# A seventh home for expert matrices, and hidden rows turned by VectorE instead of TensorE

## The chip, the cores and the metric

The kernel runs on one core of a Trainium2 chip. The metric is the device time of one execution in microseconds (us); lower is better. Everything is float32.

## What is computed

Two transformer blocks over 512 tokens of width 1024. The first is differential attention followed by a mixture of experts; the second mixes neighbourhood attention with a Fourier mixer. The change touches the experts, and one small step of the second block. The experts, cut to what matters:

```python
logit_g = xt @ w_group + b_group            # 4 groups; the best one is taken
top_v, top_i = lax.top_k(softmax(logit_e), 2)   # 2 of the 4 experts of that group
h = silu(x @ w_gate[e]) * (x @ w_up[e])     # 1024 -> 512, 16 experts e
y += combine[:, e] * (h @ w_down[e])        # 512 -> 1024
```

In the second block the attention output is divided by its row sums (the softmax denominators) and multiplied by a gate.

## The kernel before, in words

**Sets and quads.** Each token goes to two experts. The picked rows are laid out in 12 sets of 128 rows (four tiles of 32 rows, one expert each), and an expert owns three tiles. Four experts (a quad) fill three sets a, b, c. There are four quads. Each set needs three products: gate, up and down. In a product four tiles of 32 columns of TensorE work side by side, each with its own expert's matrix, 64 matmul records per product.

**Matrices.** Each of the 16 experts has a gate, an up and a down matrix of 2 MB, 48 in all, which SyncE loads in one order, `order`, sorted by `moe_load` (L195). Load i goes to slot i % 6 of `ring`, beginning at ring slots 4, 5, 0, 1, 2, 3. Its DMA is issued (L780 to L797, the issue itself is L698) only when the last product that reads load i - 6 has filled its bank: `used` names that product, which for rank r of a quad is that of set min(r, 2). SyncE issues in this fixed order and waits in it, so a load whose slot is late holds back all loads behind it. Set p of a quad reads ranks 4p/3 to (4p+3)/3: a reads 0 and 1, b reads 1 and 2, c reads 2 and 3. The products wait for their matrices with `landed`.

**The first loads.** `FIRST_LOADS` (L191) puts gate 0, up 0, gate 1, gate 2, gate 3, up 1 first; the loads behind them are up 2, up 3 (loads 6 and 7), down 0 to 3 (8 to 11), and then 12 for each quad: gates, ups, downs. Load 3 is issued last of the first six, when `cv_products` has read ring slot 1.

**Order of the work.** `moe_steps` (L157) writes it out by hand and all engines follow it. The first quad is gate a, up a, gate b, gate c, (picks), up b, hid a, up c, hid b, down a, last_T, hid c, down b, down c; later quads have their three gates first. Gate and up products share two PSUM banks in turn (`mm`), so each product needs the one two before it to be drained: ScalarE drains gates with Silu into `sg`, VectorE drains ups with one multiplication (L2325) into `hid`. `hid` steps are four TensorE transposes per set (L1190, recorded at L885), copied by ScalarE to `hidT` (L1685). `down` (L1196) reads `hidT`; its output is copied and stored to `y_d` by ScalarE's queue.

**Rows of x.** GpSimd gathers a set's rows from DRAM into one of two buffers `xg` with four indirect DMAs (L2718). VectorE turns them in 32x32 blocks and multiplies them by a gain (`x_turn`, L2284: L2300 and L2304). VectorE's order in the first quad: set 0, set 1, up a's multiplication, set 2, picks, up b's.

**Homes.** `buf_c` (2 MB) holds the normed rows `xs2` until they are stored to `xq_d`, then `sg`, `hidT` and `hid`.

**Second block.** Per column block m (four of them), `diag` on VectorE takes the reciprocal of the row sums (L2569) and multiplies it into an identity of 128x1024 (L2572); `spread` on TensorE (L1444) multiplies ones by it, two products of 64 output rows and 512 columns.

Of the kernel before, what the change touches and what calls it, by code (L numbers as in the profile page):

```python
# [63 lines left out]
W_IN, W_OUT, W_MOE = 0, (6, 9), 10  # L64
# [115 lines left out]
def x_set_in(m, s):  # L180


    return s + 1 if m == 0 and s < PASSES - 1 else None
# [12 lines left out]
FIRST_LOADS = [(0, 0), (1, 0), (0, 1), (0, 2), (0, 3), (1, 1)]  # L196


def moe_load(q, m, r):
    return W_MOE + (FIRST_LOADS.index((m, r)) if (q, m, r) < (1, 0, 0) and (m, r) in FIRST_LOADS else 12 * q + 4 * m + r)  # L200

# [72 lines left out]
def build(nc, ctx, A, out):  # L274
# [114 lines left out]
    rden_diag = o_sb[:].rearrange("p (h g n) -> p h g n", h=2, g=4)  # L389
# [111 lines left out]
    for name, m in moe_steps():  # L501
        if name in ("gate", "up"):
            book("mm", name, m)
        elif name == "hid":
            book("tp", "hid", m)
# [41 lines left out]
    slot_of, loads = {}, [10, 9, 9, 10, 9, 9]  # L547
# [5 lines left out]
    def buf(c, n):  # L553
        return bufs[c][n % 2]
# [52 lines left out]
    w_landed = [sem(f"w_landed{i}") for i in range(SLOTS)]  # L607
# [22 lines left out]
    ids_zeroed, ids_stored = sem("ids_zeroed"), sem("ids_stored")  # L630
    x_turned, x_ready, xq_stored = sem("x_turned"), sem("x_ready"), sem("xq_stored")
# [51 lines left out]
    u_ready = sem("u_ready")  # L683

# [10 lines left out]
    def _(sp):  # L695
# [84 lines left out]
        for i in [0, 1, 4, 2, 5, 3, *range(SLOTS, len(order))]:  # L780
# [91 lines left out]
    def _(pe):  # L872
        mm, transpose = nc.tensor.matmul, nc.tensor.transpose

        def landed(i, more=0):

            others = 1 if i >= SLOTS and i % SLOTS in (1, 2) else 0
            pe.wait_ge(w_landed[i % SLOTS], more * 16 + 16 * (i // SLOTS + 1 - others))
# [294 lines left out]
        def gate_or_up(m, s):  # L1173
# [6 lines left out]
            for q, r in (tiles[0], tiles[3]):  # L1180
                landed(moe_load(q, m, r))
            for k in range(KD):
                for j, (q, r) in enumerate(tiles):
                    rows = slice(SUB * j, SUB * (j + 1))
                    last = mm(buf("mm", n)[rows, :], x_part[:, j, k, :], slot(moe_load(q, m, r))[:, k, :],  # L1185
                              start=(k == 0), stop=(k == KD - 1))
            fill(last, "mm", n)

        def hid_transposes(s):
            drained(pe, "mm", turn["mm", "up", s])  # L1190
            n = turn["tp", "hid", s]
            claim(pe, "tp", n)
            transposes(n, [hid[:, s % 2, g * P:(g + 1) * P] for g in range(FC)])

        def down(s):
            n = turn["sc", "down", s]  # L1196
            claim(pe, "sc", n)
            drained(pe, "tp", turn["tp", "hid", s])
            tiles = [moe_tile(s, j) for j in range(4)]
            for q, r in (tiles[0], tiles[3]):  # L1200
                landed(moe_load(q, 2, r))
            for m in range(2):
                for f in range(FC):
                    for j, (q, r) in enumerate(tiles):
                        rows = slice(SUB * j, SUB * (j + 1))
                        last = mm(buf("sc", n)[rows, m, :], hidT[:, s % 3, f * P + SUB * j:f * P + SUB * (j + 1)],  # L1206
                                  slot(moe_load(q, 2, r), FC)[:, f, m * CH:(m + 1) * CH],
# [3 lines left out]
        for name, s in moe_steps():  # L1211
# [4 lines left out]
            elif name == "hid":  # L1216
                hid_transposes(s)
# [14 lines left out]
        with pe.If(spills > 0):  # L1232
            for s in (SETS - 2, SETS - 1):
                drained(pe, "tp", turn["tp", "hid", s])
                drained(pe, "sc", turn["sc", "down", s])
            pe.sem_inc(spill_pe, 1)
            with pe.Fori(0, SPILL) as o:
                with pe.If(spills > o):
# [14 lines left out]
                    for g in range(FC):  # L1253
                        last = transpose(TP[0][:, g * P:(g + 1) * P], hid[:, 0, g * P:(g + 1) * P], ident[:])
# [3 lines left out]
                    for m in range(2):  # L1258
                        for f in range(FC):
                            last = mm(SC[1][:, m, :], hidT[:, 0, f * P:(f + 1) * P],  # L1260
# [101 lines left out]
        for s in range(MIXER_STEPS):  # L1362
            for name, m in mixer_steps(s):
# [80 lines left out]
                elif name == "spread":  # L1444
# [37 lines left out]
    def _(act):  # L1482
# [191 lines left out]
        for name, s in moe_steps():  # L1674
            if name == "gate":
# [4 lines left out]
                ins = S.activation(sg[:, s % 3, :], buf("mm", n), ACT.Silu)  # L1680
                drain(ins, "mm", n)
            elif name == "hid":
                n = turn["tp", "hid", s]
                filled(act, "tp", n)
                drain(S.copy(hidT[:, s % 3, :], buf("tp", n)), "tp", n)  # L1685
# [9 lines left out]
        with act.If(spills > 0):  # L1695
# [3 lines left out]
            with act.Fori(0, SPILL) as o:  # L1699
                with act.If(spills > o):  # L1700
                    act.wait_ge(spill_pe, 4 * o + 3)
                    S.activation(sg[:, 0, :], SC[0][:, 0, :], ACT.Silu).then_inc(spill_act, 1)
                    act.wait_ge(spill_pe, 4 * o + 4)
                    S.copy(hidT[:, 0, :], TP[0]).then_inc(spill_act, 1)
# [144 lines left out]
    def _(dve):  # L1849
# [461 lines left out]
        for name, s in moe_steps():  # L2311
            if name == "x":
                x_turn(s)
            elif name == "gate" and x_set_in(0, s) is not None:
                x_turn(x_set_in(0, s))
# [3 lines left out]
            elif name == "up":  # L2319
# [10 lines left out]
        with dve.If(spills > 0):  # L2330
            with dve.Fori(0, SPILL) as o:
                with dve.If(spills > o):
# [8 lines left out]
                    V.tensor_tensor(hid[:, 0, :].rearrange("p (k q) -> p q k", k=FC), by_row(sg[:, 0, :]),  # L2341
# [202 lines left out]
        for s in range(MIXER_STEPS):  # L2544
            for name, m in mixer_steps(s):
# [82 lines left out]
    def _(pool):  # L2628
# [115 lines left out]
        pool.wait_ge(y_stored[1], 16 * (SETS // 2 - 1))  # L2744
        def gather_rows(t):
# [122 lines left out]
```

## Time and profile before

| | us |
|---|---|
| median of 3 runs | 901.18 (900.95 to 901.24) |
| the profiled execution, its own time | 901.18 |
| its span, first to last instruction | 899.4 |
| TensorE busy | 887.7 (99%) |
| VectorE busy | 386.4 |
| ScalarE busy | 213.6 |
| GpSimd busy | 172.2 |
| moved by DMA | 184.28 MB, of which the expert stage (331 to 600 us) 108.40 MB at 403 GB/s |

Times in the profile count from the span's first instruction; the time of an execution is 1.8 us more than the span. L12 is line 12 of the kernel before. Matmul ends are modelled and overlap by about 0.08 us, so the distance between two starts is the cost of what lies between.

### The profile page before, as it was taken

To read this page: it belongs to the slowest core of one execution; us is meant where nothing else is said; L and a number is where in the kernel's file an instruction comes from. 1 tells how busy PE (TensorE), PEld (TensorE's weight loads), DVE (VectorE), ACT (ScalarE), POOL (GpSimd) and SP (SyncE) were. 2 spreads that over 40 slices of the span, in tenths; PEclk is the share of its full clock that TensorE was granted. 3 is DMA by queue.
4 is the path that set the end of the run, shared out by engine and by line. 5 is a ranking of instruction groups with operands and counts; after the bars stand their busy time and mean duration, and the time that the engine had idled before them with its cause. 6 is when DMAs were issued, how large, how long until landed. Compare 5 with 4: busy or idle time off the path is not lost.

```text
span 899.4 us, 13457 instructions
## 1 busy us (share of the span) xinstructions
PE 887.7 (99%) x5562; PEld 502.7 (56%) x5562; DVE 386.4 (43%) x814; ACT 213.6 (24%) x468; POOL 172.2 (19%) x160
## 2 busy tenths in 40 slices
PE   9999999999999989999999999999999999999998
PEld 5588875455565543333333333344688888866553
DVE  2764543357764346310310310048635542354456
ACT  2211213345544310010110110115201111643420
POOL 3212220000002044140230200033201303191000
PEclk9999999999999999999999999999999999999999
DMA  9945559124010738999999999961382102700002
GB/s 329 326 113 188 188 181 391 60 94 188 1 47 9 271 125 331 405 413 429 423 420 428 420 430 426 401 239 47 110 163 96 51 24 68 249 11 1 2 1 93
DMA packets 54830, 184.28 MB, mean 205 GB/s; under 512 B 15049, under 2 KB 15717, under 8 KB 48497
## 3 DMA queue, kind: packets, MB, share of 16 engines
q1 hardware_dynamic: 46368, 162.41, 48.0%
q0 software_dynamic: 4912, 14.18, 4.3%
q10 hardware_dynamic: 3488, 6.82, 2.0%
q8 instruction: 45, 0.74, 0.3%
q14 instruction: 17, 0.13, 0.0%
HBM read 168.70 MB, written 16.79 MB: 206 GB/s over the span
## 4 chain that ended last, share of the span: by engine, by line
PE 90%; DVE 3%; DMA 2%; ACT 2%; POOL 1%; issue 1%; SPq 0%; DVEq 0%; ACTq 0%; POOLq 0%
PE psum L981 20%; PE psum L1185 18%; PE psum L1206 9%; PE psum L1083 6%; PE psum L885 6%; PE psum L1031 4%; PE psum L1008 4%; PE psum L1457 3%; PE psum L1337 2%; PE psum L1299 2%; PE psum L1045 2%; PE psum L1062 2%; PE psum L1406 2%; PE psum L1110 2%; PE psum L944 1%
## 5 line engine op out<-in xcount | busy, mean ns | idle before, releaser
L1185 PE MATMUL psum<-ring,buf_a 128*32 128x512 f32 x1536 | 166.4, 592 | 1.6 <-issue 1.6
L1185 PEld LDWEIGHTS psum<-ring,buf_a 128*32 128x32 f32 x1536 | 51.6, 110 | 112.8 <-issue 112.8
L1206 PE MATMUL psum<-ring,buf_c 128*32 128x512 f32 x768 | 84.1, 593 | 0.0
L2718 POOL DMA_INDIRECT buf_b<-xq_d,o_sb x48 | 52.6, 1096 | 157.5 <-DVE buf_a L2300 125.1
L2649 POOL TENSOR_TENSOR qk_st<-qk_st,half 128x8 f32<-128x8 f32 x26 | 43.6, 1677 | 160.2 <-DVE qk_st L2384 74.5
L2325 DVE TENSOR_TENSOR buf_c<-buf_c,psum 128x512 f32<-128x512 f32 x12 | 13.1, 1093 | 141.0 <-PE psum L1185 141.0
L981 PE MATMUL psum<-ring,buf_a 128*128 128x256 f32 x320 | 70.9, 380 | 0.0
L981 PE MATMUL psum<-ring,buf_b 128*128 128x256 f32 x288 | 64.8, 380 | 0.0
L981 PEld LDWEIGHTS psum<-ring,buf_a 128*128 128x128 f32 x320 | 60.1, 190 | 8.2 <-issue 0.4
L1948 DVE TENSOR_TENSOR s_buf<-s_buf,psum 128x512 f32<-128x512 f32 x52 | 35.3, 685 | 61.2 <-PE psum L981 58.7
L981 PEld LDWEIGHTS psum<-ring,buf_b 128*128 128x128 f32 x288 | 53.9, 190 | 7.5 <-issue 0.6
L1083 PE MATMUL psum<-ring,buf_b 128*128 128x512 f32 x128 | 57.9, 592 | 0.0
L1206 PEld LDWEIGHTS psum<-ring,buf_c 128*32 128x32 f32 x768 | 24.1, 110 | 54.0 <-issue 54.0
L1031 PE MATMUL psum<-ring,buf_b 128*128 128x512 f32 x96 | 43.9, 595 | 0.2 <-ACT buf_a L1500 0.2
L1008 PE MATMUL psum<-ring,buf_b 128*128 128x512 f32 x96 | 43.0, 595 | 0.9 <-DMA ring<-in_da_w_in 0.8
L1598 ACT ACTIVATE s_buf<-s_buf,nmx 128x128 f32<-128x128 f32 (+3 forms) x64 | 35.1, 550 | 30.7 <-DVE nmx L2100 30.7
L2300 DVE STREAM_TRANSPOSE buf_a<-buf_b 128x1024 f32<-128x1024 f32 x11 | 22.8, 2074 | 39.9 <-DMA buf_b<-xq_d,o_sb 39.9
L2100 DVE CUSTOM_DVE_ANT_0 s_buf<-psum,g_x 128x128 f32<-128x128 f32 (+3 forms) x64 | 27.6, 488 | 27.0 <-PE psum L1045 26.9
L1083 PEld LDWEIGHTS psum<-ring,buf_b 128*128 128x128 f32 x128 | 22.9, 190 | 22.0 <-issue 22.0
L1923 DVE TENSOR_TENSOR ring<-ring 128x1024 f32<-128x1024 f32 x23 | 27.9, 1220 | 10.5 <-PE psum L981 10.4
L2649 POOL TENSOR_TENSOR o_st<-o_st,half 128x8 f32<-128x8 f32 x4 | 6.6, 1641 | 129.4 <-DVE o_st L2127 129.4
L885 PEld LDWEIGHTS psum<-ident,pd 128*128 128x128 f32 x184 | 21.2, 140 | 14.9 <-issue 11.0
(319 smaller groups left out, 1229.9 us busy)
## 6 DMA issues: line engine op xcount, KB each, us to landing
ring<-in_moe_w_gate SPq DMA_DIRECT2D x16, 2048.0 KB, 13.7
ring<-in_moe_w_up SPq DMA_DIRECT2D x16, 2048.0 KB, 14.8
ring<-in_moe_w_down SPq DMA_DIRECT2D x16, 2048.0 KB, 13.9
ring<-in_w_in SPq DMA_DIRECT2D x7, 2048.0 KB, 12.5
ring<-in_w_ada SPq DMA_DIRECT2D x6, 2048.0 KB, 9.8
ring<-in_da_w_in SPq DMA_DIRECT2D x5, 2048.0 KB, 14.4
y_d<-ring POOLq DMA_DIRECT2D x1, 5632.0 KB, 22.0
y_d<-buf_b ACTq DMA_DIRECT2D x11, 512.0 KB, 11.5
```

The lines of the kernel that those rows point to most:

```text
L885: last = transpose(buf("tp", n)[:, g * P:(g + 1) * P], block_in, ident[:])
L981: last = mm(out_bank[:, a * 256:(a + 1) * 256], still, moving, start=(k == 0), stop=(k == KD // 2 - 1))
L1008: last = mm(buf("mm", n), hT[:, k, t * P:(t + 1) * P], slot(W_IN + c)[:, k, :], start=(k == 0), stop=(k == KD - 1))
L1031: last = mm(buf("mm", n), hT[:, k, t * P:(t + 1) * P], slot(W_IN + c)[:, k, :], start=(k == 0), stop=(k == KD - 1))
L1083: last = mm(buf("mm", n), oT[:, k, t * P:(t + 1) * P], slot(W_OUT[c])[:, k, :], start=(k == 0), stop=(k == KD - 1))
L1185: last = mm(buf("mm", n)[rows, :], x_part[:, j, k, :], slot(moe_load(q, m, r))[:, k, :], start=(k == 0), stop=(k == KD - 1))
L1206: last = mm(buf("sc", n)[rows, m, :], hidT[:, s % 3, f * P + SUB * j:f * P + SUB * (j + 1)], slot(moe_load(q, 2, r), FC)[:, f, m * CH:(m + ...
L1598: last = S.activation(sc, sc, ACT.Exp, bias=nmx[:, m % 2, c:c + 1], scale=-1.0, accum_out=den[:, m % 2, c:c + 1])
L1923: V.tensor_tensor(w[f"T{n}"], w[left], w[right], op).then_inc(t_ready[f], 1)
L1948: V.tensor_tensor(two(part[out]) if dst is None else dst, two(part[left]), two(bank(f, j, step)), ALU.add).then_inc(sum_done[f], 1)
L2649: G.tensor_tensor(dst, src, half[:, 0:width], ALU.pow).then_inc(signal, 1)
L2718: pool.indirect_dma_start(out=xg[:, s % 2, j * 256:(j + 1) * 256], out_offset=None, in_=xn_quarters, in_offset=bass.IndirectOffsetOnAxis(a ...
```

## The change

It gives the expert loads a seventh home, `buf_c`, so that load i waits for the reader of load i - 7; `sg`, `hidT` and `hid` move out of `buf_c` into `buf_d`, `s_buf` and `pT`. In the order of loads gate 2 and up 2 change places: gate 2 becomes load 6 (in `buf_c`, issued once the normed rows are stored) and up 2 becomes load 3 (in ring slot 1). VectorE's multiplication becomes 16 instructions on 32x128 each, which write the four row tiles' pieces so that one 32x32 block transpose of 128x512 yields `hidT`; the TensorE transposes and ScalarE's copies go. Set 2's rows are turned ahead of up a's multiplication. In the second block the reciprocals are used, broadcast over 64 columns, as TensorE's weights against the identity.

```diff
+MOE_HOMES = [4, 5, 0, 1, 2, 3, SLOTS]
+LANDED_BEFORE = [2, 1, 1, 2, 1, 1, 0]
...
-        todo += [("up", b), ("hid", a), ("up", c)]
-        todo += [("hid", b), ("down", a)]
+        todo += [("up", b), ("up", c), ("down", a)]
         if q == 0:
             todo.append(("last_T", 0))
-        todo += [("hid", c), ("down", b)]
+        todo.append(("down", b))
...
-FIRST_LOADS = [(0, 0), (1, 0), (0, 1), (0, 2), (0, 3), (1, 1)]
+FIRST_LOADS = [(0, 0), (1, 0), (0, 1), (1, 2), (0, 3), (1, 1), (0, 2)]
...
-    sg = buf_c[:, 0:1536].rearrange("p (b f) -> p b f", b=3)
-    hidT = buf_c[:, 1536:3072].rearrange("p (b f) -> p b f", b=3)
-    hid = buf_c[:, 3072:4096].rearrange("p (b f) -> p b f", b=2)
+    sg = [buf_d[:, 1024:1536], buf_d[:, 1536:2048], s_buf[:, 1, 0, :]]
+    hidT = [s_buf[:, 1, 1, :], s_buf[:, 0, 0, :], s_buf[:, 0, 1, :]]
+    hid = [pT[:, 0, :], pT[:, 1, :]]
...
+    def moe_home(i):
+
+        home = MOE_HOMES[i % len(MOE_HOMES)]
+        return home, 16 * (LANDED_BEFORE[home] + i // len(MOE_HOMES) + 1)
...
-        for i in [0, 1, 4, 2, 5, 3, *range(SLOTS, len(order))]:
+        for i in [0, 1, 4, 2, 5, 6, 3, *range(len(MOE_HOMES), len(order))]:
...
+            elif i == 6:
+                store_rows(TT - 1)
+                for b in range(2):
+                    filled(sp, "tp", turn["tp", "xT2_last", b])
+                sp.wait_ge(xq_stored, TT * 16)
             elif i == 3:
-                store_rows(TT - 1)
                 filled(sp, "sc", turn["sc", "cv"])
...
             else:
-                used(*order[i - SLOTS])
-            load(moe_load(q, m, r), matrix(m, 4 * q + r), FC if m == 2 else KD)
+                used(*order[i - len(MOE_HOMES)])
+            home, _ = moe_home(i)
+            sp.dma_start(moe_weights(i, FC if m == 2 else KD), matrix(m, 4 * q + r)).then_inc(w_landed[home], 16)
...
-        def hid_transposes(s):
...
-            drained(pe, "tp", turn["tp", "hid", s])
+            pe.wait_ge(hid_turned, s + 1)
...
                 elif name == "spread":
...
-                    for hh in range(2):
-                        last = mm(buf("tp", n)[hh * DH:(hh + 1) * DH, :], ones[:, 0:DH],
-                                  o_sb[:, hh * 512:(hh + 1) * 512], start=True, stop=True)
+                    for g in range(4):
+                        for hh in range(2):
+                            last = mm(buf("tp", n)[hh * DH:(hh + 1) * DH, g * P:(g + 1) * P],
+                                      rden[:, m % 2, 2 * g + hh:2 * g + hh + 1].to_broadcast([P, DH]), ident[:], start=True, stop=True)
...
+                if s == 2:
+                    act.wait_ge(last_ready, 2 * TT)
+                ins = S.activation(sg[s % 3], buf("mm", n), ACT.Silu)
...
-            elif name == "gate" and x_set_in(0, s) is not None:
-                x_turn(x_set_in(0, s))
+            elif name == "gate" and s == 0:
+                x_turn(1)
+                x_turn(2)
...
-                if s >= 2:
-                    filled(dve, "tp", turn["tp", "hid", s - 2])
-                drain(V.tensor_tensor(hid[:, s % 2, :].rearrange("p (k q) -> p q k", k=FC), by_row(sg[:, s % 3, :]),
-                                      by_row(buf("mm", n)), ALU.mult), "mm", n)
+                for j in range(4):
+                    rows = slice(SUB * j, SUB * (j + 1))
+                    for to in range(4):
+                        columns = slice(to * P, (to + 1) * P)
+                        last = V.tensor_tensor(
+                            hid[s % 2][SUB * to:SUB * (to + 1), j * P:(j + 1) * P].rearrange("p (k a) -> p k a", k=FC),
+                            sg[s % 3][rows, columns].rearrange("p (a k) -> p k a", k=FC),
+                            buf("mm", n)[rows, columns].rearrange("p (a k) -> p k a", k=FC), ALU.mult)
+                drain(last, "mm", n)
+                drained(dve, "mm", n)
+                if s >= 3:
+                    filled(dve, "sc", turn["sc", "down", s - 3])
+                V.transpose(hidT[s % 3], hid[s % 2]).then_inc(hid_turned, 1)
...
-                    link(V.reciprocal(rden[:, m % 2, :], rden[:, m % 2, :]))
-                    if m > 0:
-                        dve.wait_ge(mix_ready, m)
-                    V.tensor_tensor(rden_diag, ident[:].unsqueeze(1).unsqueeze(1).to_broadcast([P, 2, 4, P]),
-                                    rden[:, m % 2, :].rearrange("p (g h) -> p h g", h=2).unsqueeze(3).to_broadcast([P, 2, 4, P]),
-                                    ALU.mult).then_inc(rden_ready, 1)
+                    V.reciprocal(rden[:, m % 2, :], rden[:, m % 2, :]).then_inc(rden_ready, 1)
...
+        pool.wait_ge(hid_turned, SETS)
         def gather_rows(t):
```

## Rows read from the trace of the kernel before

**Rows 1.** The page: busy time of each engine, then granted clock and GB/s by slice

```profile
PE 887.7 (99%) x5562; PEld 502.7 (56%) x5562; DVE 386.4 (43%) x814; ACT 213.6 (24%) x468; POOL 172.2 (19%) x160
...
PEclk9999999999999999999999999999999999999999
GB/s 329 326 113 188 188 181 391 60 94 188 1 47 9 271 125 331 405 413 429 423 420 428 420 430 426 401 239 47 110 163 96 51 24 68 249 11 1 2 1 93
```

**Rows 2.** The page: the chain that ended last, by line

```profile
PE psum L981 20%; PE psum L1185 18%; PE psum L1206 9%; PE psum L1083 6%; PE psum L885 6%; PE psum L1031 4%; PE psum L1008 4%; PE psum L1457 3%; PE psum L1337 2%; PE psum L1299 2%; PE psum L1045 2%; PE psum L1062 2%; PE psum L1406 2%; PE psum L1110 2%; PE psum L944 1%
```

**Rows 3.** Timeline of TensorE, expert stage: start, us, engine line op, count, idle before

```profile
331.67 34.54 PE L1185 MATMUL psum<-ring,buf_a 128*32 128x512 f32 x320 [1.57 <-issue]
...
373.73 0.66 PE L885 MATMUL psum<-ident,buf_c 128*128 128x128 f32 x4
...
381.32 2.05 PE L1226 MATMUL psum<-ident,pd 128*128 128x128 f32 x16
...
397.50 34.52 PE L1185 MATMUL psum<-ring,buf_a 128*32 128x512 f32 x320
...
525.44 34.52 PE L1185 MATMUL psum<-ring,buf_a 128*32 128x512 f32 x320
...
589.53 3.70 PE L1299 MATMUL psum<-ring,buf_d 128*128 128x512 f32 x8
```

**Rows 4.** Windows: us, busy time per engine, granted clock, DMA share, GB/s

```profile
361.00:373.00 12.00, 12.00 (x116) 3.98 (x109) 1.09 (x1) 0.59 (x1) 0.00 (x0) 1.00 0.98 412
377.00:545.00 168.00, 168.00 (x1552) 52.84 (x1548) 33.59 (x23) 18.48 (x25) 31.74 (x28) 1.00 1.01 423
```

**Rows 5.** Expert loads issued in 338 to 353 us, their issues and time to landing

```profile
L698 SPq DMA_DIRECT2D ring<-in_moe_w_up x2: 328/330/332, 338.8 to 345.7; - x2
...
DMA to landing us min/median/max: 8.4/8.9/9.5
```

**Rows 6.** The same view of load 10, the first quad's third down matrix

```profile
L698 SPq DMA_DIRECT2D ring<-in_moe_w_down x1: 432/432/432, 359.8 to 359.8; - x1
...
DMA to landing us min/median/max: 12.1/12.1/12.1
```

**Rows 7.** The same view of load 11, the first quad's fourth down matrix

```profile
L698 SPq DMA_DIRECT2D ring<-in_moe_w_down x1: 328/328/328, 366.3 to 366.3; - x1
...
DMA to landing us min/median/max: 11.4/11.4/11.4
```

**Rows 8.** The same view of load 41, the last quad's second up matrix

```profile
L698 SPq DMA_DIRECT2D ring<-in_moe_w_up x1: 444/444/444, 526.1 to 526.1; - x1
...
DMA to landing us min/median/max: 19.2/19.2/19.2
```

**Rows 9.** Timeline of VectorE, first expert sets

```profile
338.57 2.07 DVE L2300 STREAM_TRANSPOSE buf_a<-buf_b 128x1024 f32<-128x1024 f32 x1 [7.01 <-DMA buf_b<-xq_d,o_sb]
340.67 1.23 DVE L2304 TENSOR_TENSOR buf_a<-buf_a,gain 128x1024 f32<-128x1024 f32 x1
```

**Rows 10.** Timeline of GpSimd: the gathers around set 2's last one

```profile
332.82 1.00 POOL L2718 DMA_INDIRECT buf_b<-xq_d,o_sb  x1 [0.30 <-issue]
...
338.03 1.00 POOL L2718 DMA_INDIRECT buf_b<-xq_d,o_sb  x1 [0.30 <-issue]
```

**Rows 11.** Groups of VectorE by form: busy us, mean ns of one, idle before

```profile
L1948 DVE TENSOR_TENSOR s_buf<-s_buf,psum 128x512 f32<-128x512 f32 x52 | 35.3, 685 | 61.2 <-PE psum L981 58.7 <-issue 1.8
...
L2325 DVE TENSOR_TENSOR buf_c<-buf_c,psum 128x512 f32<-128x512 f32 x12 | 13.1, 1093 | 141.0 <-PE psum L1185 141.0
...
L2280 DVE TENSOR_SCALAR pd<-s_buf,slot_f,weight 128x128 f32<-128x128 f32 x8 | 2.1, 342 | 0.0
...
L2223 DVE TENSOR_TENSOR s_buf<-picks,r_a 128x128 f32<-128x128 f32 x1 | 0.3, 293 | 0.0
```

**Rows 12.** Spread products of the second block: instructions, and what their engine waited for

```profile
L1449 PE MATMUL psum<-o_sb,ones x16: 592/618/643, 791.6 to 867.9; 128*64 128x512 f32 x16
...
  DVE o_sb L2572: 2.0, 4
```

More of the change, by code:

```diff
@@ L177, in moe_steps @@
     return todo
-def x_set_in(m, s):
-    return s + 1 if m == 0 and s < PASSES - 1 else None
 SUB_SETS = 4 * SETS
@@ L193, in moe_tile @@
     return q, (4 * p + j) // PASSES
-FIRST_LOADS = [(0, 0), (1, 0), (0, 1), (0, 2), (0, 3), (1, 1)]
+FIRST_LOADS = [(0, 0), (1, 0), (0, 1), (1, 2), (0, 3), (1, 1), (0, 2)]
 def moe_load(q, m, r):
-    return W_MOE + (FIRST_LOADS.index((m, r)) if (q, m, r) < (1, 0, 0) and (m, r) in FIRST_LOADS else 12 * q + 4 * m + r)
+    return FIRST_LOADS.index((m, r)) if (q, m, r) < (1, 0, 0) and (m, r) in FIRST_LOADS else 12 * q + 4 * m + r
 PROJ2 = ([("ck", t) for t in range(CT)]
@@ L544, in build @@
     sc_out = count["sc"]
-    slot_of, loads = {}, [10, 9, 9, 10, 9, 9]
+    slot_of, loads = {}, [9, 8, 8, 9, 8, 8]
     for name, i in (("k", 4), ("v", 5), ("q", 0), ("f_in", 4), ("na_gate", 5), ("f_gate", 0),
@@ L606, in build @@
     early_loaded, late_loaded = sem("early_loaded"), sem("late_loaded")
-    w_landed = [sem(f"w_landed{i}") for i in range(SLOTS)]
+    w_landed = [sem(f"w_landed{i}") for i in range(SLOTS + 1)]
     pool_consts = sem("pool_consts")
@@ L683, in build, with moe_weights @@
     u_ready = sem("u_ready")
+    def moe_home(i):
+        home = MOE_HOMES[i % len(MOE_HOMES)]
+        return home, 16 * (LANDED_BEFORE[home] + i // len(MOE_HOMES) + 1)
+    def moe_weights(i, k):
+        home, _ = moe_home(i)
+        w = ring[:, home, :] if home < SLOTS else buf_c[:]
+        return w.rearrange("p (k n) -> p k n", k=k)
     def spill_count(eng):
@@ L795, in _ @@
             else:
-                used(*order[i - SLOTS])
-            load(moe_load(q, m, r), matrix(m, 4 * q + r), FC if m == 2 else KD)
+                used(*order[i - len(MOE_HOMES)])
+            home, _ = moe_home(i)
+            sp.dma_start(moe_weights(i, FC if m == 2 else KD), matrix(m, 4 * q + r)).then_inc(w_landed[home], 16)
             if i == 2:
@@ L873, in _, with landed, landed_matrix @@
         mm, transpose = nc.tensor.matmul, nc.tensor.transpose
-        def landed(i, more=0):
-            others = 1 if i >= SLOTS and i % SLOTS in (1, 2) else 0
-            pe.wait_ge(w_landed[i % SLOTS], more * 16 + 16 * (i // SLOTS + 1 - others))
+        def landed(i):
+            pe.wait_ge(w_landed[i % SLOTS], 16 * (i // SLOTS + 1))
+        def landed_matrix(i):
+            home, landings = moe_home(i)
+            pe.wait_ge(w_landed[home], landings)
         def slot(i, k=KD):
@@ L1184, in gate_or_up @@
                     rows = slice(SUB * j, SUB * (j + 1))
-                    last = mm(buf("mm", n)[rows, :], x_part[:, j, k, :], slot(moe_load(q, m, r))[:, k, :],
+                    last = mm(buf("mm", n)[rows, :], x_part[:, j, k, :], moe_weights(moe_load(q, m, r), KD)[:, k, :],
                               start=(k == 0), stop=(k == KD - 1))
             fill(last, "mm", n)
-        def hid_transposes(s):
[L1190 to L1193, printed above, removed]
         def down(s):
@@ L1205, in down @@
                         rows = slice(SUB * j, SUB * (j + 1))
-                        last = mm(buf("sc", n)[rows, m, :], hidT[:, s % 3, f * P + SUB * j:f * P + SUB * (j + 1)],
-                                  slot(moe_load(q, 2, r), FC)[:, f, m * CH:(m + 1) * CH],
+                        last = mm(buf("sc", n)[rows, m, :], hidT[s % 3][:, (FC * j + f) * SUB:(FC * j + f + 1) * SUB],
+                                  moe_weights(moe_load(q, 2, r), FC)[:, f, m * CH:(m + 1) * CH],
                                   start=(f == 0), stop=(f == FC - 1))
@@ L1233, in _ @@
             for s in (SETS - 2, SETS - 1):
-                drained(pe, "tp", turn["tp", "hid", s])
                 drained(pe, "sc", turn["sc", "down", s])
@@ L1253, in _ @@
                     for g in range(FC):
-                        last = transpose(TP[0][:, g * P:(g + 1) * P], hid[:, 0, g * P:(g + 1) * P], ident[:])
+                        last = transpose(TP[0][:, g * P:(g + 1) * P], hid[0][:, g * P:(g + 1) * P], ident[:])
                     last.then_inc(spill_pe, 1)
@@ L1259, in _ @@
                         for f in range(FC):
-                            last = mm(SC[1][:, m, :], hidT[:, 0, f * P:(f + 1) * P],
+                            last = mm(SC[1][:, m, :], hidT[0][:, f * P:(f + 1) * P],
                                       ring[:, 1, f * D + m * CH:f * D + (m + 1) * CH], start=(f == 0), stop=(f == FC - 1))
@@ L1701, in _ @@
                     act.wait_ge(spill_pe, 4 * o + 3)
-                    S.activation(sg[:, 0, :], SC[0][:, 0, :], ACT.Silu).then_inc(spill_act, 1)
+                    S.activation(sg[0], SC[0][:, 0, :], ACT.Silu).then_inc(spill_act, 1)
                     act.wait_ge(spill_pe, 4 * o + 4)
-                    S.copy(hidT[:, 0, :], TP[0]).then_inc(spill_act, 1)
+                    S.copy(hidT[0], TP[0]).then_inc(spill_act, 1)
                     act.wait_ge(spill_pe, 4 * o + 5)
@@ L2340, in _ @@
                     dve.wait_ge(spill_act, 3 * o + 2)
-                    V.tensor_tensor(hid[:, 0, :].rearrange("p (k q) -> p q k", k=FC), by_row(sg[:, 0, :]),
+                    V.tensor_tensor(hid[0].rearrange("p (k q) -> p q k", k=FC), by_row(sg[0]),
                                     by_row(SC[0][:, 1, :]), ALU.mult).then_inc(spill_dve, 1)
```

17 lines of the change are left out of this document (4 added, 13 removed).

## The prediction

> **What bounds the kernel now.** I read the page first: TensorE is busy 887.7 of 899.4 us at full granted clock [rows 1]. The chain of waits says the same: nearly all of it is TensorE products, and the expert products, L1185 and L1206, are 27% of the span [rows 2]. By that view alone every microsecond taken off TensorE is a microsecond gained. So I read next what else is full while those products run. The GB/s by slice stand at 405 to 430 through the expert stage [rows 1], and the windows give a DMA share of 0.98 for 361 to 373 us and of 1.01, at 423 GB/s, for 377 to 545 us [rows 4]. So TensorE and DMA are both full there, and the question is which one has slack. A quad repeats every (525.44 - 397.50) / 2 = 63.97 us [rows 3]; at 423 GB/s that moves 27.1 MB. A quad's matrices are 12 x 2.097 = 25.2 MB, and its three gathered sets of rows and three output stores are six blocks of 0.52 MB, 3.1 MB, together 28.3 MB, or 66.9 us. DMA is the slower by some 3 us per quad, and the loads made ahead in the first quad pay for it.
>
> How much of that lead is left at the end, the landing of load 41 tells (the last quad's second up matrix, which up a needs). It is issued at 526.1 and takes 19.2 us: it lands at 545.3 [rows 8]. Up a can start when the three gates are done: 34.52 / 5 = 6.90 us a product, 525.44 + 3 x 6.90 = 546.1 [rows 3]. Slack: 0.8 us. The lead is used up just at the end.
>
> **What the change takes off TensorE.** Without the three groups of hid transposes a quad is 9 x 6.90 = 62.1 us instead of 63.97 [rows 3], so 1.87 x 4 = 7.5 us go. With 0.8 us of slack this counts only if load 41 comes some 7 us earlier. ScalarE's 12 copies go too; it sat idle for long before each of its steps, so they are worth nothing.
>
> **What it does to the loads.** All follows from who releases which home, so I write out the new order. Sorted, the loads are 0 gate 0, 1 up 0, 2 gate 1, 3 up 2, 4 gate 3, 5 up 1, 6 gate 2, 7 up 3, 8 to 11 down 0 to 3, then as before. Gate 2 comes early, in time when DMA is nearly idle; up 2 takes its place in the issue after the cv products. Then load i waits for the reader of load i - 7: up 3 for gate a, down 0 for up a, down 1 for gate b. Load 10, down 2, waits for load 3, which is now up 2, and its reader is up c, the last of the first quad's six gate and up products. Before, load 10 waited for load 4, read by gate c, and went out at 359.8 us, load 11 at 366.3 [rows 6, 7]. SyncE issues in order, so loads 11 to 14 stand behind load 10, though their homes are long free.
>
> When does up c end? Before, its hid transposes follow at 373.73 [rows 3]. One group of 0.58 us ahead of it goes, so 373.2, plus what VectorE costs the first quad. There gate c needs the bank of up a drained, at 331.67 + 3 x 6.90 = 352.4. VectorE now turns set 2 ahead of that. Set 1's turning and gain take it to 340.67 + 1.23 = 341.9 [rows 9]. Set 2's last gather is issued at 338.03; set 1's was issued at 332.82 and its turning could start at 338.57, so 5.7 us later [rows 9, 10], which gives set 2 at 343.8 at the latest and the 341.9 above at the earliest; I take 343. With 2.07 + 1.23 [rows 9] VectorE is free at 346.3.
>
> Then come 16 instructions of 32x128. None like them is in the trace. A contiguous 128x512 takes 685 ns and a 128x128 one 293 ns, so 1.02 ns an element and 0.16 us fixed; the strided one takes 1093 ns, so 1.82 ns an element [rows 11]. One of the new ones reads with a stride: 0.16 + 128 x 1.82 ns = 0.39 us. Lower bound: back-to-back instructions overlap, as the eight of L2280, which fill 2.1 us at 342 ns each [rows 11], so 0.08 less, 16 x 0.31 = 5.0 us. Upper bound: no overlap and 0.1 us of start each, 16 x 0.49 = 7.8. I take no overlap, 16 x 0.39 = 6.3 us, since the one that is nearest to it in work is the strided row. The Trainium skill, VectorE: DVE Perf Modes, section Two Vector instructions with no wait between them, says that an instruction whose output starts in another group of 32 partitions than the last one's waits until all earlier ones are finished; by it all 16 would stand alone, 6.3 us, and by the overlap of the row 5.0; no row here shows such an instruction.
>
> So up a's bank is free at 352.6, 0.2 us late, at the bounds 0 to 2.5 us late; with the waits between engines I take 0.8 us. Up c ends at 374.0. In the later quads up c needs up a's bank one product after up a's end: 6.3 against 6.90 us, hidden at my value, 0.9 us a quad at the upper bound. The block transposes of 128x512 (half of 2.07, about 1.1 us a set) and the new order before down are covered by the two products that lie between; without that cover they would cost 1.1 us each. The picks delay the Silu of gate c, which has until up c claims its bank, 14 us.
>
> **The sum.** A load alone lands 8.4 to 9.5 us after its issue, 8.9 in the middle [rows 5]. Load 10 goes out at 374.1 and lands at 383.0, against 359.8 + 12.1 = 371.9 before [rows 6]: 11.1 us late. DMA was full in 361 to 373 [rows 4] and now runs dry there. Loads 11 to 14 are issued at once behind it; at full rate a matrix takes 2.097 / 0.428 = 4.9 us (0.428 is the rate of the fullest slices [rows 1]), load 11 lands at 387.9 against 366.3 + 11.4 = 377.7 [rows 7]: 10.2 us late. From there to load 41 DMA never rested before [rows 4], and the same 30 matrices, gathers and stores are still to be moved, so nothing is caught up: load 41 lands at 545.3 + 10.2 = 555.5. The seventh home helps no more, since the homes were never what a saturated stream waited for. TensorE has by then waited for matrices several times, and the transposes saved have gone into these waits. Behind load 41 there are six products, 6 x 6.90 = 41.4: the expert stage ends at 596.9, against 589.53 [rows 3]. That is +7.4 us.
>
> **The second block.** Before, TensorE and its weight loads sat idle for the L2572 product 2.0 us in 4 places [rows 12], some of it beside running matmuls; the reciprocal alone is ready 1.2 us sooner. The spread has the same columns in all: 4 records of 512 become 16 of 128, two side by side. I take -0.5 us, between 0 and -2.0. What follows the expert stage is only moved. Sum: +6.9 us. The profiled execution took 901.18, which is the median too, so 901.2 + 6.9 = 908.1 us.
>
> **Rivals.**
> *TensorE sets the end after all, faster.* If the loads kept their lead (the release of load 10 as early as before, or a deeper queue that moves more than 428 GB/s), the whole 7.5 + 0.5 us count: 893.2. For it speaks a 99% busy TensorE; against it the full DMA windows and 0.8 us of slack. 10%.
> *The shift is partly recovered, about no change.* If DMA's full share hides waste that an early backlog removes, 7 of the 10.2 us come back, and the end is near 901. Against it: 425 to 430 GB/s in slice after slice. 9%.
> *Worse, a VectorE-bound product.* If the 16 instructions take over 6.90 us, each up c waits, and the last quad's comes behind load 41, where nothing absorbs it. At 0.7 us each (twice the row of 128x128 and more) 11.2 us: up c waits 4.3 us, down c for its turning some 4 more, about 8 us beyond the forecast: 916. It decides from 0.43 us an instruction. 6%.
> *Worse, the clock.* TensorE will stand still for several us at some loads. In this trace its granted clock is full everywhere [rows 1] and its longest idle in the stage is 1.57 us [rows 3], so what a longer one does is not seen. Six products at half clock would be 41.4 us more at worst; but the early waits are followed by others for DMA, which absorb a slow product, and the last ones before load 41 are 1 to 3 us long. One product at half clock behind load 41: +6.9, so 915. The Trainium skill, TensorE: Matmul & The Clock Gate, section Why this matters for your kernels, warns of idle gaps between bursts that bring the clock back to 1.2 GHz; no row here shows one. The case has 5%.
>
> **How the numbers follow.** The forecast has 70%, its own range 904 to 911.5 (load time alone 8.4 to 9.5, bank wait 0 to 2.5, second block 0 to -2, some traffic moved into the dry stretch -2). A measurement of this kernel can tell 0.2%, 1.8 us. Faster 11%: the first rival and a little of the second. Same 8%. Slower 81%. The range leaves out the first rival and most of the two worst: 900.5 to 913.
>
> **What would show it.** Right: a gap in SyncE's issues of loads to about 374 us, five at once then, a low DMA share in 361 to 374; TensorE idle for DMA at the second quad's gate a and up a; load 41 near 555; no L885 between expert products; 16 multiplications in 5.0 to 7.8 us. Wrong: load 10 issued before 370 us, or no wait of L1185 for a DMA.

## The result, and the profile after

The changed kernel takes 907.4 us (907.15 to 908.11, 4 runs) against 901.07 us of the kernel before on the same chip: ratio 1.0069, 95% interval 1.0055 to 1.0082. It is 6.3 us slower. The profiled execution has a span of 905.6 us, 6.2 more than before.

The page first: engine times, granted clock and GB/s by slice, and the chain of waits by engine.

```profile
PE 884.6 (98%) x5562; PEld 512.0 (57%) x5562; DVE 450.7 (50%) x1002; ACT 206.7 (23%) x456; POOL 170.8 (19%) x160
...
PEclk9999999999999999989999999999999999999999
GB/s 326 325 112 187 186 194 393 41 94 186 1 47 29 313 171 315 184 423 424 426 421 423 428 427 426 408 318 48 81 160 93 84 24 59 214 54 1 1 1 93
...
PE 82%; DMA 10%; DVE 3%; ACT 2%; POOL 1%; issue 1%; SPq 0%; DVEq 0%; ACTq 0%; POOLq 0%
```

TensorE is busy 3 us less and the span is 6 us longer. The last row shows the shares of the chain. In the kernel before the same row was:

```profile
PE 90%; DVE 3%; DMA 2%; ACT 2%; POOL 1%; issue 1%; SPq 0%; DVEq 0%; ACTq 0%; POOLq 0%
```

DMA has gone from 2% to 10%, TensorE from 90% to 82%. The 17th number of the GB/s (about 362 to 385 us) has fallen from 405 to 184 [rows 1], and in the clock the next slice, the 18th (385 to 408 us), now reads 8.

What TensorE waited for from 325 to 615 us, which is the expert stage and the start of the second block (us in total, times, longest):

```profile
PE psum L1198 <- DMA buf_c<-in_moe_w_gate: 4.5, 1, 4.5
PE psum L1198 <- DMA ring<-in_moe_w_up: 3.3, 1, 3.3
...
PE psum L1198 <- DMA buf_c<-in_moe_w_up: 1.2, 1, 1.2
PE psum L898 <- DVE buf_a L2382: 0.5, 1, 0.5
PE psum L1198 <- DMA ring<-in_moe_w_gate: 0.2, 1, 0.2
```

The same view of the kernel before, 325 to 610 us, has one row, the wait ahead of the stage:

```profile
PE psum L1185 <- issue: 1.6, 1, 1.6
```

So no expert product waited for a DMA before. Now four waits, two on `buf_c` and two on the ring, sum to 9.2 us. The row of L898 is a new wait of 0.5 us in the second block. Where the waits for matrices come from shows in SyncE's timeline (start, us to the last issue of the group):

```profile
345.81 28.48 SPq L806 DMA_DIRECT2D ring<-in_moe_w_down  x4
374.33 0.44 SPq L806 DMA_DIRECT2D ring<-in_moe_w_gate  x1
374.82 0.68 SPq L806 DMA_DIRECT2D buf_c<-in_moe_w_gate  x1
375.54 5.14 SPq L806 DMA_DIRECT2D ring<-in_moe_w_gate  x2
```

The first row is four issues from 345.8 to 374.3 us: up a's and gate b's releases let loads 8 and 9 out, then nothing goes until up c is done (load 10 goes at 373.5), and then five go within some 2 us. Where DMA stood meanwhile, by windows (columns as in [rows 4]):

```profile
361.00:373.50 12.50, 12.50 (x120) 3.78 (x116) 6.56 (x17) 0.09 (x1) 0.00 (x0) 1.00 0.00 1
377.00:545.00 168.00, 160.05 (x1448) 56.22 (x1444) 74.16 (x130) 13.88 (x17) 31.68 (x28) 0.97 1.01 424
```

Its share is 0.00 for 361 to 373.5 us, where it was 0.98, and 1.01 from then on, as before. So the hole is never filled. Here are load 10 and load 41, each with its time to landing:

```profile
L806 SPq DMA_DIRECT2D ring<-in_moe_w_down x1: 328/328/328, 373.5 to 373.5; - x1
DMA to landing us min/median/max: 7.8/7.8/7.8
```

```profile
L806 SPq DMA_DIRECT2D buf_c<-in_moe_w_up x1: 327/327/327, 532.5 to 532.5; - x1
DMA to landing us min/median/max: 21.6/21.6/21.6
```

Load 10 lands at 373.5 + 7.8 = 381.3 (before 371.9 [rows 6]), load 41 at 532.5 + 21.6 = 554.1 (before 545.3 [rows 8]): 9.4 and 8.8 us late. TensorE's timeline shows where the stage begins and where it ends:

```profile
331.82 14.36 PE L1198 MATMUL psum<-ring,buf_a 128*32 128x512 f32 x130 [1.56 <-issue]
...
400.61 1.07 PE L1198 MATMUL psum<-ring,buf_a 128*32 128x512 f32 x3 [4.46 <-DMA buf_c<-in_moe_w_gate]
...
595.57 3.70 PE L1303 MATMUL psum<-ring,buf_d 128*128 128x512 f32 x8
```

The second row is the second quad's gate a: 4.46 us of waiting for the matrix in `buf_c`. The last is the first product of the second block, at 595.57 instead of 589.53 [rows 3]: +6.0 us. VectorE's timeline in the first quad:

```profile
345.06 1.22 DVE L2307 TENSOR_TENSOR buf_a<-buf_a,gain 128x1024 f32<-128x1024 f32 x1
346.20 6.37 DVE L2331 TENSOR_TENSOR pT<-buf_d,psum 32x128 f32<-32x128 f32 x16
352.60 0.71 DVE L2339 STREAM_TRANSPOSE s_buf<-pT 128x512 f32<-128x512 f32 x1
...
366.70 6.40 DVE L2331 TENSOR_TENSOR pT<-buf_d,psum 32x128 f32<-32x128 f32 x16 [6.30 <-PE psum L1198]
...
373.88 6.39 DVE L2331 TENSOR_TENSOR pT<-s_buf,psum 32x128 f32<-32x128 f32 x16
```

The 16 products take 6.37 us and the block transpose 0.71; set 2 is ready at 346.3 and up a's bank is drained at 352.6. The last two rows are up b and up c: they start 7.18 us apart, so one set costs VectorE a little more than the 6.9 us that a product costs TensorE.

### The profile page after: what moved, and what is told of

It is laid out like the page before. It is cut to its first block, busy times and chain, and to the rows that moved or that the text cites. A ratio compares the mean times of both kernels' runs of the same rounds, so it can differ in the third digit from the quotient of the medians.

```text
span 905.6 us, 13630 instructions
## 1 busy us (share of the span) xinstructions
PE 884.6 (98%) x5562; PEld 512.0 (57%) x5562; DVE 450.7 (50%) x1002; ACT 206.7 (23%) x456; POOL 170.8 (19%) x160
## 4 chain that ended last, share of the span: by engine, by line
PE 82%; DMA 10%; DVE 3%; ACT 2%; POOL 1%; issue 1%; SPq 0%; DVEq 0%; ACTq 0%; POOLq 0%
PE psum L994 20%; PE psum L1198 14%; PE psum L1213 6%; PE psum L1096 6%; PE psum L898 5%; PE psum L1044 4%; PE psum L1021 4%; DMA buf_c<-in_moe_w_gate 3%; PE psum L1462 3%; DMA ring<-in_moe_w_up 3%; DMA buf_c<-in_moe_w_up 2%; PE psum L1341 2%; PE psum L1303 2%; PE psum L1058 2%; PE psum L1075 2%; PE psum L1410 2%
## 5 line engine op out<-in xcount | busy, mean ns | idle before, releaser
L1198 PE MATMUL psum<-ring,buf_a 128*32 128x512 f32 x1344 | 170.3, 604 | 10.7 <-DMA buf_c<-in_moe_w_gate 4.5
L1198 PEld LDWEIGHTS psum<-ring,buf_a 128*32 128x32 f32 x1344 | 55.8, 112 | 108.6 <-issue 106.8
L2331 DVE TENSOR_TENSOR pT<-buf_d,psum 32x128 f32<-32x128 f32 x128 | 49.3, 385 | 83.6 <-PE psum L1198 81.9
L1213 PE MATMUL psum<-ring,s_buf 128*32 128x512 f32 x672 | 83.4, 592 | 0.0
L1213 PEld LDWEIGHTS psum<-ring,s_buf 128*32 128x32 f32 x672 | 27.4, 110 | 44.2 <-issue 44.1
L1198 PE MATMUL psum<-buf_c,buf_a 128*32 128x512 f32 x192 | 51.2, 605 | 0.0
L1675 ACT COPY buf_b<-psum 128x1024 f32<-128x1024 f32 x11 | 11.1, 1012 | 148.3 <-PE psum L1213 148.3
## 6 DMA issues: line engine op xcount, KB each, us to landing
ring<-in_moe_w_gate SPq DMA_DIRECT2D x13, 2048.0 KB, 20.6
```

Source lines behind the costliest of these rows:

```text
L1198: last = mm(buf("mm", n)[rows, :], x_part[:, j, k, :], moe_weights(moe_load(q, m, r), KD)[:, k, :], start=(k == 0), stop=(k == KD - 1))
L1213: last = mm(buf("sc", n)[rows, m, :], hidT[s % 3][:, (FC * j + f) * SUB:(FC * j + f + 1) * SUB], moe_weights(moe_load(q, 2, r), FC)[:, f, ...
L2331: last = V.tensor_tensor(hid[s % 2][SUB * to:SUB * (to + 1), j * P:(j + 1) * P].rearrange("p (k a) -> p k a", k=FC), sg[s % 3][rows, colum ...
```

## The experiments

All were timed beside runs of the kernel before on the same chip (901.0 to 901.15 us).

**e1: the two matrices exchanged back.** One line of the changed kernel.

```diff
-FIRST_LOADS = [(0, 0), (1, 0), (0, 1), (1, 2), (0, 3), (1, 1), (0, 2)]
+FIRST_LOADS = [(0, 0), (1, 0), (0, 1), (0, 2), (0, 3), (1, 1), (1, 2)]
```

> The changed kernel with gate 2 and up 2 exchanged back in the order of loads (up 2 is load 6, in buf_c; gate 2 is load 3). Theory (DMA stream set back because load 10 waits for up c): load 10 goes out at gate c's end, near 360 us, DMA stays full, the stream is one matrix (4.9 us) ahead of the kernel before, load 41 lands near 541 instead of 554, which is within 1 us of the time at which TensorE without transposes wants it; the expert stage ends near 583, so about 7 us below the kernel before, 893.5 to 896. Rival (the products of 32x128 or the other new waits make the change slow): still 903 or more, since they are untouched. Rival (seven homes or DMA into buf_c are slow in themselves): 901 or more.

Measured 894.61 us, ratio 0.9936 (0.9922 to 0.9949), within the expected range. The whole loss came from which matrix stands in position 3. SyncE's timeline, TensorE's waits in the expert stage and load 41:

```profile
345.46 14.96 SPq L806 DMA_DIRECT2D ring<-in_moe_w_down  x4
```

```profile
PE psum L1198 <- DMA buf_c<-in_moe_w_up: 0.2, 1, 0.2
PE psum L1198 <- DVE pT L2331: 0.2, 1, 0.2
```

```profile
L806 SPq DMA_DIRECT2D buf_c<-in_moe_w_up x1: 328/328/328, 519.7 to 519.7; - x1
...
DMA to landing us min/median/max: 20.6/20.6/20.6
```

The four issues that took 28.48 us take 14.96. Load 41 lands at 519.7 + 20.6 = 540.3, which is 5.0 us, one matrix, earlier than in the kernel before. DMA costs TensorE 0.2 us in the stage, and the second block begins at 581.79. This kernel beats both.

**e2: six homes.** The changed kernel with VectorE's turning and the old homes and order of loads.

```diff
-MOE_HOMES = [4, 5, 0, 1, 2, 3, SLOTS]
+MOE_HOMES = [4, 5, 0, 1, 2, 3]
-FIRST_LOADS = [(0, 0), (1, 0), (0, 1), (1, 2), (0, 3), (1, 1), (0, 2)]
+FIRST_LOADS = [(0, 0), (1, 0), (0, 1), (0, 2), (0, 3), (1, 1)]
-        for i in [0, 1, 4, 2, 5, 6, 3, *range(len(MOE_HOMES), len(order))]:
+        for i in [0, 1, 4, 2, 5, 3, *range(len(MOE_HOMES), len(order))]:
-            elif i == 6:
-                store_rows(TT - 1)
...
             elif i == 3:
+                store_rows(TT - 1)
-    slot_of, loads = {}, [9, 8, 8, 9, 8, 8]
+    slot_of, loads = {}, [10, 9, 9, 10, 9, 9]
```

> The changed kernel with six homes and the old order of loads: VectorE turns the hidden rows, no transposes on TensorE, nothing gained for the loads. Theory: loads 10 to 47 land as in the kernel before, load 41 near 545, and behind it six products of 6.9 us: expert stage ends near 586.7 instead of 589.5, and 0.5 us from the second block: 897.5 to 898.5. Rival (TensorE sets the end): the whole 7.5 us of transposes are gained, 893. Rival (VectorE's 16 products cost time): 901 or more.

Measured 899.63 us, ratio 0.9985 (0.9976 to 0.9994). Of 7.5 us taken off TensorE 1.4 reach the end. TensorE's waits in the stage:

```profile
PE psum L1194 <- DMA ring<-in_moe_w_up: 2.7, 2, 2.0
PE psum L1194 <- DMA ring<-in_moe_w_gate: 1.5, 1, 1.5
...
PE psum L1194 <- DVE pT L2327: 0.7, 1, 0.7
...
PE psum L1209 <- DMA ring<-in_moe_w_down: 0.3, 1, 0.3
```

Most of the saved time has become waits for loads, 4.5 us; another 0.7 us is the wait for up a's bank. The time is 1.1 us above the expected range: the second block begins at 587.55, 0.85 us later than reckoned, about what the wait for the bank costs, and takes 0.8 us longer than reckoned.

**e3: the late release by itself.** The kernel before with one wait more, in front of load 10.

```diff
                 used(*order[i - SLOTS])
+            if i == 10:
+                used(0, 1, 2)
```

> The kernel before with one wait more: SyncE holds load 10 until up c of the first quad is done (and so loads 11 and 12 with it). Nothing else changes. Theory: load 10 goes out near 374 instead of 360, the stream is 10 us late from there on, load 41 lands near 556 and the six products with their three transpose groups end the expert stage near 599: 909 to 911. Rival (a late stream is caught up, so the release is not the cause): 901 to 903.

Measured 909.16 us, ratio 1.0090 (1.0074 to 1.0105): the kernel before, made slower by 8.2 us with this wait alone. TensorE's waits:

```profile
PE psum L1187 <- DMA ring<-in_moe_w_gate: 4.3, 1, 4.3
PE psum L1187 <- DMA ring<-in_moe_w_up: 1.9, 2, 1.1
```

The waits end at 401.8, 489.3 and 554.3 us, where those of the changed kernel end at 400.6, 489.3 and 554.2, and the longest is 4.3 us against 4.5. The second block begins at 597.83, 8.3 us later than before.

**e4: the spread undone.** The changed kernel with VectorE's product of reciprocals and identity and the two products of 512 columns.

```diff
-                    for g in range(4):
...
-                                      rden[:, m % 2, 2 * g + hh:2 * g + hh + 1].to_broadcast([P, DH]), ident[:], start=True, stop=True)
+                    for hh in range(2):
+                        last = mm(buf("tp", n)[hh * DH:(hh + 1) * DH, :], ones[:, 0:DH],
+                                  o_sb[:, hh * 512:(hh + 1) * 512], start=True, stop=True)
...
-                    V.reciprocal(rden[:, m % 2, :], rden[:, m % 2, :]).then_inc(rden_ready, 1)
+                    link(V.reciprocal(rden[:, m % 2, :], rden[:, m % 2, :]))
+                    if m > 0:
+                        dve.wait_ge(mix_ready, m)
+                    V.tensor_tensor(rden_diag, ident[:].unsqueeze(1).unsqueeze(1).to_broadcast([P, 2, 4, P]),
...
```

> The changed kernel with the second block's part undone: reciprocals multiplied into the identity by VectorE, two products of 512 columns. Theory: 0.5 us slower than the changed kernel, 907.6 to 908.3, from one idle of 0.45 us at the first spread. Rival: up to 2 us (all four places where the weight loads stood idle), 909.4; or nothing.

Measured 909.69 us, ratio 1.0093 (1.0079 to 1.0107), 2 us over the changed kernel. That is above the expected range and at its rival's 909.4, but the interval overlaps that of the changed kernel (1.0055 to 1.0082) a little. A part is not the spread's: its expert stage ended at 596.58, 1.0 us later than that of the changed kernel's profile. From there to the end of the span it takes 311.3 us, the changed kernel 310.0. So the spread is worth 1.3 us here, and 1.1 of it is one wait at the first spread:

```profile
PE psum L1454 <- DVE o_sb L2585: 1.1, 1, 1.1
```

That wait was 0.5 us in the kernel before. VectorE's first product of reciprocals and identity, before and in e4:

```profile
790.10 1.45 DVE L2572 TENSOR_TENSOR o_sb<-ident,rden 128x1024 f32<-128x1024 f32 x1
```

```profile
797.87 2.14 DVE L2585 TENSOR_TENSOR o_sb<-ident,rden 128x1024 f32<-128x1024 f32 x1
```

The same instruction took 0.7 us longer in e4; the other three took 1.22 to 1.23 us in both kernels. What lengthened it is not known. Without these 0.7 us the spread is worth some 0.6 us, near the 0.5 that was reckoned.

**e5: the changed kernel once more**, with no edit, as the measure of e6 and e8.

> The changed kernel itself, unedited, on the same chip as the next three, so that they can be compared with it. All theories: 907 to 908.

Measured 907.64 us, ratio 1.0074 (1.0060 to 1.0088). Its profile has a wait that the first profile of this kernel did not have, for up a's bank:

```profile
PE psum L1198 <- DVE pT L2331: 1.2, 1, 1.2
```

Its second block begins at 596.14 (595.57 in the first profile).

**e6 and e7: half loads.** From load 16 on, only half of each matrix is moved. In e6 in the changed kernel, in e7 in the kernel before (there with `ring` and `w_landed` by slot).

```diff
+            part = (FC if m == 2 else KD) // (2 if i >= 16 else 1)
-            sp.dma_start(moe_weights(i, FC if m == 2 else KD), matrix(m, 4 * q + r)).then_inc(w_landed[home], 16)
+            sp.dma_start(moe_weights(i, FC if m == 2 else KD)[:, 0:part, :],
+                         matrix(m, 4 * q + r)[:, 0:part, :]).then_inc(w_landed[home], 16)
```

> The changed kernel, with loads 16 to 47 bringing only the first half of each matrix (the other half of the home keeps old numbers, so the expert outputs differ). Theory (the DMA stream sets the end): loads 10 to 15 are whole, so the wait of 4 us at the second quad's gate a stays with its slow matmuls, but no later one: TensorE runs from there without a wait, 27 products of 6.9 us from about 400.3, and the expert stage ends near 588 instead of 595: 899.5 to 901. Rival (VectorE's products or banks set it): no change, 907.

> The kernel before, with loads 16 to 47 bringing only the first half of each matrix (expert outputs differ). Theory (TensorE sets the end there, DMA just keeps up): no change, 900.5 to 901.5. Rival (DMA slows the kernel before too, by contention or unseen waits): faster by more than 1 us.

Measured: e6 899.68 us, ratio 0.9987 (0.9978 to 0.9996), e7 900.78 us, ratio 0.9999 (0.9990 to 1.0009). The changed kernel gains 8 us from lighter loads, the kernel before nothing. The window of e6 behind its one wait for a matrix:

```profile
405.00:586.00 181.00, 181.00 (x1692) 66.28 (x1688) 81.32 (x165) 13.47 (x17) 19.33 (x17) 1.00 0.73 263
```

TensorE is busy for all of the 181 us while DMA has a share of 0.73. So VectorE's products hold nothing up there: the rival in which they set the pace is out.

**e8: set 2 turned behind up a.** The changed kernel with VectorE's old order.

```diff
-            elif name == "gate" and s == 0:
-                x_turn(1)
-                x_turn(2)
+            elif name == "gate" and s < 2:
+                x_turn(s + 1)
```

> The changed kernel with set 2's rows turned behind up a's 16 products, as in the kernel before. Theory: up a ends at 345.4; 6.4 us of products, 0.7 of block transposes and 3.3 of x_turn bring set 2's rows to 355.8, where gate c could start at 352.3: 3.5 us late, up c and load 10 as much later, and as the stream is full from there on the whole 3.5 us reach the end: 910 to 911.5. Rival (a delay in the first quad is absorbed by the lead of the loads): 907 to 908.

Measured 912.08 us, ratio 1.0119 (1.0103 to 1.0134), 4.4 us over e5 and 0.6 over the expected range. The waits attributed to no engine, and the window behind gate c's start:

```profile
PE psum L1198 <- issue: 5.2, 2, 3.6
```

```profile
356.00:359.00 3.00, 3.00 (x20) 1.03 (x24) 2.62 (x14) 0.00 (x0) 2.39 (x3) 0.63 0.94 403
```

Of the 5.2 us 1.6 are the old wait ahead of the stage, and 3.6 are the wait of gate c. Behind it the granted clock is 0.63 of full on average, so the delay of the first quad is longer than the wait. All of it reaches the end: the second block begins at 600.37, 4.2 us later than in e5.

**e9: the home alone.** Seven homes in e1's order, with TensorE's transposes, ScalarE's copies, VectorE's one multiplication and its order of turning set 2 of the kernel before.

```diff
-        todo += [("up", b), ("up", c), ("down", a)]
+        todo += [("up", b), ("hid", a), ("up", c)]
+        todo += [("hid", b), ("down", a)]
...
-            pe.wait_ge(hid_turned, s + 1)
+            drained(pe, "tp", turn["tp", "hid", s])
...
-                V.transpose(hidT[s % 3], hid[s % 2]).then_inc(hid_turned, 1)
+                drain(V.tensor_tensor(hid[s % 2].rearrange("p (k q) -> p q k", k=FC), by_row(sg[s % 3]),
+                                      by_row(buf("mm", n)), ALU.mult), "mm", n)
```

> Seven homes with gate 2 and up 2 in the order of e1, but the hidden rows turned by TensorE and copied by ScalarE as in the kernel before, with VectorE's one multiplication. So the loads gain their matrix of lead, and TensorE loses nothing. Theory: TensorE bound it before and does so still, load 41 lands near 540 with 5 us to spare: 900 to 901.5, no gain from the home alone. Rival (the home is what brought e1's 6.4 us): 895 to 897.

Measured 900.47 us, ratio 0.9993 (0.9984 to 1.0002): no difference. The first product of the second block:

```profile
589.47 3.70 PE L1314 MATMUL psum<-ring,buf_d 128*128 128x512 f32 x8
```

589.47 against 589.53 [rows 3]. With e1, e2 and the kernel before this makes a square: six homes and TensorE's transposes 901.0, six homes and VectorE 899.6, seven and TensorE 900.5, seven and VectorE 894.6. Either half alone brings 1.4 us at most; together they bring 6.4. The three changed kernels of the square also have the spread of the second block, worth some 0.5 us in each.

**e10: no change of the group of partitions.** Of the 16 products, each now writes the group of 32 partitions that it reads.

```diff
-                            hid[s % 2][SUB * to:SUB * (to + 1), j * P:(j + 1) * P].rearrange("p (k a) -> p k a", k=FC),
+                            hid[s % 2][SUB * j:SUB * (j + 1), to * P:(to + 1) * P].rearrange("p (k a) -> p k a", k=FC),
```

> The changed kernel with each of the 16 products writing to the group of 32 partitions that it reads (the hidden rows end up in the wrong place, so the expert outputs differ). The output's group then changes 3 times in a set instead of 15 times. Theory (an instruction that changes the group of partitions waits until the ones ahead are finished; one that does not overlaps, as L2280 does): the 16 take 5.0 to 5.4 us instead of 6.4. Rival (16 x 0.39 is the work itself): 6.4 still. The time of the kernel stays at 907 to 908 with both, since DMA sets the end.

Measured 907.0 us, ratio 1.0068 (1.0053 to 1.0084), and for the first 16:

```profile
346.29 5.22 DVE L2331 TENSOR_TENSOR pT<-buf_d,psum 32x128 f32<-32x128 f32 x16
```

5.22 us against 6.37, though a single one is nearly as long as before (378 and 385 ns): the difference is overlap. In the other sets it is the same, 5.17 to 5.24 us against 6.36 to 6.40.

## Why the prediction was right, and where a term was off

**The sign and the mechanism.** The step that carries the forecast is that load 10 has to wait for up c. It went out at 373.5, reckoned 374.1; DMA ran dry as reckoned; next to nothing was caught up. e3 puts this wait alone into the kernel before and makes it 8.2 us slower, e1 takes it out of the changed kernel and makes that 13 us faster. e6 and e7 show that DMA's stream sets the end of the changed kernel and not of the kernel before. Two readings beside it were wrong. Load 14 goes to the home of up 3, which only up c frees, so its home was not long free; this changed nothing, since it stood behind load 10. And that the seventh home helps no more holds for the changed kernel only: with the order of e1 it puts load 41 ahead by one matrix, and with VectorE's turning that is worth 5.0 us (899.6 in e2, 894.6 in e1).

**The load behind an empty queue** was reckoned at 8.9 us and took 7.8 (8.0 in e5), less than the 8.4 to 9.5 that its bounds allowed. This is the term that was too large. **The wait for up a's bank** was reckoned at 0.8 us, and it differs between executions: under 0.1 us in the first profile of the changed kernel, 1.2 in e5's, 1.1 in e4, 0.7 in e2. VectorE began to turn set 2 at 342.95 us in the first and at 343.71 in e5, when its rows had landed. So 0.8 us was a fair middle. In the first profile the two together make load 41 late by 8.8 us instead of 10.2, and the stage ends at +6.0 instead of +7.4 (+6.6 in e5).

**The 16 products** were reckoned at 6.3 us and took 6.4. e10 shows why no overlap had to be taken: where the output's group of partitions stays for four in a row they take 5.2, near the bound of 5.0. This agrees with the Trainium skill, VectorE: DVE Perf Modes, section Two Vector instructions with no wait between them, by which an instruction whose output starts in another group of 32 partitions starts only when all earlier ones have finished. The block transpose, reckoned at 1.1 us from one that reads with a stride, took 0.71 and hid as forecast. With it a set costs VectorE 7.2 us, above TensorE's 6.9, but only three sets follow each other, and in e6 TensorE never waits for them.

**The second block** was reckoned at -0.5 us and came out at +0.1 (310.0 us from its first product to the end of the span, 309.9 before). The spread itself gains: the wait of [rows 12] is gone, and e9, which has that edit too, takes 309.5. But a wait of 0.5 us is new, for the first tile of rows. The sentence that what follows the expert stage is only moved was wrong. VectorE's first addition of gathered output rows:

```profile
602.97 2.61 DVE L2361 SCALAR_TENSOR_TENSOR x<-buf_c,weight,x 128x1024 f32<-128x1024 f32 x2 [20.14 <-DMA buf_c<-y_d,row_i]
```

It starts 7.4 us behind the second block's first product; before it was 5.7, at 595.20, and its next at 597.63. The first gather of these rows, before and after:

```profile
590.79 0.96 POOL L2750 DMA_INDIRECT buf_c<-y_d,row_i  x1 [77.38 <-DMA y_d<-buf_b]
```

```profile
597.40 0.96 POOL L2759 DMA_INDIRECT buf_c<-y_d,row_i  x1 [69.12 <-DMA y_d<-buf_b]
```

Two delays add up. The gather waits for the store of an output set and goes out 1.8 us behind the second block's first product, before 1.3; and it lands 5.5 us after its issue, before 4.4. The runs with full loads in which TensorE no longer transposes have both delays, and the wait (e1 and e2 0.6 us). e9 and e3, in which it does transpose, have neither, though e3's loads are as late as the changed kernel's. e6, with half the loads, has the first delay and not the second, and waits 0.2 us. So lateness of the loads does not bring them, and loads in flight can explain the second delay at most. The cause stays open.

The two misses have opposite signs: the stage was reckoned 1.4 us too high and the second block 0.6 us too low. That 908.1 came as near to 907.4 as it did is in part luck.

**The rivals.** TensorE as the bound, 893.2: e1 shows that it is where the change leads once the release is right, 894.6. The shift partly recovered: out, since load 10 lands 9.4 us late and load 41 still 8.8. VectorE as the bound: out, by e6. The clock: its mechanism is real. The windows of the wait at gate a and of what follows it:

```profile
396.00:400.40 4.40, 0.15 (x4) 0.00 (x0) 2.58 (x2) 1.01 (x1) 0.00 (x0) 0.76 1.01 420
400.40:405.00 4.60, 4.39 (x24) 1.28 (x28) 0.66 (x1) 0.00 (x0) 3.52 (x4) 0.50 1.03 428
```

Behind 4.46 us of idle the granted clock is 0.50, which is 1.2 GHz, for over 4 us. This agrees with the Trainium skill, TensorE: Matmul & The Clock Gate, section Why this matters for your kernels, which warns of idle gaps between bursts of matmuls that bring the clock back to the lower level. The slow stretches took TensorE some 4 us, by an estimate: the stage is 5.9 us longer (331.82 to 595.57 against 331.67 to 589.53), while the waits for matrices add 9.2 and the transposes gone save 7.5. They cost nothing that shows at the end, as forecast: DMA's share stayed at 1.01 from 377 to 545 us, so the next products had to wait for their matrices anyway. Behind the wait before load 41's product, 1.2 us, the clock stayed at 1.00 (554 to 562 us). In e8 it did cost, since there the slow product stands ahead of the release of load 10.

## What to carry to other kernels

Another buffer for prefetching changes who releases whom. Write out, for every load, which product frees its home, before and after; a matrix that is used last must not sit where the next load in line waits for it. And when two engines or queues are both full, look for the slack between them (one landing against one start), since work taken off the one is worth about that and no more: here the slack was 0.8 us, and of 7.5 us taken off TensorE e2 gained 1.4, some 0.5 of it in the second block.

## What the runs showed of the hardware

TensorE's granted clock read 0.50 (1.2 GHz) in windows behind the waits of 4.46 us (400.4 to 405 us) and 3.26 us (491 to 493 us) of the changed kernel; behind its wait of 1.2 us it read 1.00. Behind the wait of 3.6 us in e8 it read 0.63 over 356 to 359 us.

Sixteen VectorE instructions of 32x128 took 6.36 to 6.40 us where each wrote to another group of 32 partitions than the one before, and 5.17 to 5.24 us in e10, where the group changed three times in 16. At 378 ns for one that is an overlap of about 0.07 us with the next.

A load of 2 MB behind an empty queue landed 7.8 us after its issue (8.0 in e5). After 12.5 us in which DMA moved nothing, the stream ran at a share of 1.01 and 424 GB/s, as before it had at 423, and did not make the gap up.
